# Two heads per step in the doubling of a delta rule's triangular inverse

## The edit

TensorE and VectorE take two indices per step. TensorE issues both first products, both second products, both turns (now four indices behind instead of three), and then two or three gate tiles together. VectorE masks two heads, expands up to two, and subtracts two. The number of gate tiles in the loop stays 38. The eight filler matmuls in the last two second products' steps become six in one. The places of some weight splits and gate activations in the orders of VectorE and ScalarE move by up to two steps.

```diff
@@ -1433,7 +1433,7 @@
         O_SPREAD = [(0, 0)] + [(4, n * width(TAIL)) for n in range(DNH - 1)]
 
         SPLIT_AT = (3, 6)
-        LOW_SPLITS = (9, 14, 17, 21, 25, 31)
+        LOW_SPLITS = (8, 12, 16, 20, 24, 30)
         ROW_PLACE = ((6, 256), (6, 128), (6, 0), (4, 0), (2, 0), (1, 0), (0, 0))
 
         def sub_row(k):
@@ -1445,7 +1445,7 @@
                 return bank[3][:, 512 - T:512]
             return bank[5 if d == 1 else 7][:, 0:T]
 
-        STEP_TILES = {n: 2 if (n - DNH) % 5 == 0 else 1 for n in range(DNH, LEVELS * DNH)}
+        STEP_TILES = dict(zip(range(DNH, LEVELS * DNH, 2), (2, 2, 2) + (3, 2, 3) * 3 + (2, 2, 2, 2)))
 
         def dn_bank(d, which):
             return bank[which + 4 * (d % 2)]
@@ -1650,20 +1650,26 @@
                 turn(n)
                 if n in (0, TURN_FIRST - 1):
                     gate_tiles(2)
-            for n in range(DNH, LEVELS * DNH + 4):
-                if n < LEVELS * DNH:
-                    x_of(n)
-                if n >= LEVELS * DNH and n - 2 < LEVELS * DNH:
+            for n in range(DNH, LEVELS * DNH + 4, 2):
+                two = (n, n + 1)
+                for i in two:
+                    if i < LEVELS * DNH:
+                        x_of(i)
+                if n == LEVELS * DNH:
                     pe.wait_ge(dn["d_in"], (LEVELS - 1) * DNH)
-                    keep_clock(4, 4)
-                if DNH <= n - 2 < LEVELS * DNH:
-                    update(n - 2)
-                if TURN_FIRST + n - DNH < DNH:
-                    turn(TURN_FIRST + n - DNH)
-                if DNH <= n - 3 < (LEVELS - 1) * DNH:
-                    turn(n - 3)
-                if turn_at(n) is not None:
-                    turn_values(turn_at(n))
+                    keep_clock(6, 4)
+                for i in two:
+                    if DNH <= i - 2 < LEVELS * DNH:
+                        update(i - 2)
+                for i in two:
+                    if TURN_FIRST + i - DNH < DNH:
+                        turn(TURN_FIRST + i - DNH)
+                for i in two:
+                    if DNH <= i - 4 < (LEVELS - 1) * DNH:
+                        turn(i - 4)
+                for i in two:
+                    if turn_at(i) is not None:
+                        turn_values(turn_at(i))
                 gate_tiles(STEP_TILES.get(n, 0))
 
             keep_clock(7, 4)
@@ -1896,8 +1902,8 @@
             st.settle()
             gate_silu(0)
             gate_silu(1)
-            silu_of = {1: 2, 10: 3, 16: 4, 23: 5, 30: 6}
-            split_of = {4: 1, 6: 2, 11: 3, 17: 4, 24: 5, 31: 6}
+            silu_of = {1: 2, 10: 3, 16: 4, 22: 5, 28: 6}
+            split_of = {4: 1, 6: 2, 11: 3, 17: 4, 23: 5, 29: 6}
             for n in range((LEVELS - 1) * DNH):
                 if n in silu_of:
                     gate_silu(silu_of[n])
@@ -2069,7 +2075,7 @@
                 nc.vector.tensor_tensor(full, own, blocks_of, ALU.mult).then_inc(dn["d"], 1)
             for n in range(TURN_FIRST + 1):
                 expand(n)
-            for n in range(DNH, LEVELS * DNH + 2):
+            def masked(n):
                 if n < LEVELS * DNH:
                     lv = n // DNH
                     dve.wait_ge(dn["clear"], lv)
@@ -2082,9 +2088,8 @@
                     else:
                         nc.vector.tensor_tensor(lower(by_chunk(x_slot(n)), lv), lower(by_chunk(bank[n % 2][0:C, 0:TP]), lv),
                                                 lower(masks, lv), ALU.mult).then_inc(dn["x_out"], 1)
-                if TURN_FIRST + 1 + n - DNH < DNH:
-                    expand(TURN_FIRST + 1 + n - DNH)
-
+
+            def subtracted(n):
                 if n > DNH + 1:
                     k, lv = n - 2, (n - 2) // DNH
                     dve.wait_ge(dn["dd"], k - DNH + 1)
@@ -2095,6 +2100,14 @@
                     else:
                         nc.vector.tensor_tensor(upper(by_chunk(d_tr[:, k % DNH, :]), lv), upper(by_chunk(d_tr[:, k % DNH, :]), lv),
                                                 upper(by_chunk(bank[2 + k % 2][0:C, 0:TP]), lv), ALU.subtract).then_inc(dn["d"], 1)
+            for n in range(DNH, LEVELS * DNH + 2, 2):
+                masked(n)
+                masked(n + 1)
+                for i in (n, n + 1):
+                    if TURN_FIRST + 1 + i - DNH < DNH:
+                        expand(TURN_FIRST + 1 + i - DNH)
+                subtracted(n)
+                subtracted(n + 1)
                 if n in LOW_SPLITS:
                     split_after(dve, split_lo, "w_dn_gate", LOW_SPLITS.index(n), 0)
             for c in range(NC):
```

## What the kernel has to compute

```python
proj = hp @ w_in
qkv, og, b_logit, a_logit = jnp.split(proj, [3 * DN_HD, 4 * DN_HD, 4 * DN_HD + H], axis=-1)
...
A = jnp.where(strict, kk * dec * bc[..., :, None], 0.0)
lhs = A + jnp.eye(C, dtype=jnp.float32)
rhs = jnp.concatenate([kc * (bc * jnp.exp(gc))[..., None], vc * bc[..., None]], axis=-1)
sol = lax.linalg.triangular_solve(lhs, rhs, left_side=True, lower=True, unit_diagonal=True)
...
O = rmsnorm(O, o_gain) * jax.nn.silu(og.reshape(B, Lp, H, Dh).astype(jnp.float32))
```

## The kernel as it stood

| what | value |
|---|---|
| median of 3 runs | 1183.3 us (1179.46 to 1184.72) |
| profiled execution: its own time, and its span | 1179.79 us, 1178.0 us |
| TensorE matmul busy | 1128.0 us, 96% of the span |
| VectorE busy | 810.1 us, 69% |
| ScalarE busy | 712.7 us, 60% |
| chain that ended last, by engine | PE 81%, DVE 10%, ACT 6%, issue 2% |
| granted TensorE clock over the span | 0.988 |

### One profiled run, no edit

How to read it: one execution, slowest core, us unless ns; L and a number is a source line. 1 busy time by engine, 2 the same in 40 slices (tenths; PEclk the granted TensorE clock), 3 DMA queues, 4 the chain that set the end, 5 groups by cost and what they waited for, 6 DMA issues and landing times.

```text
span 1178.0 us, 25237 instructions
## 1 busy us (share of the span) xinstructions
PE 1128.0 (96%) x9420; PEld 1030.4 (87%) x9420; DVE 810.1 (69%) x1567; ACT 712.7 (60%) x1459; POOL 82.3 (7%) x88
## 2 busy tenths in 40 slices
PE   5999999999999989999999999999999999899997
PEld 5888888899999979989888899999888998579985
DVE  5888884777774367886545568787467665757776
ACT  7776765566564448865435566666346777456663
POOL 0000000012110000002000011111000000210000
PEclk9999999899999989999999999999999999999999
DMA  7433324255546435540220426656644544354431
GB/s 267 130 110 115 132 90 144 69 171 172 170 146 189 133 96 176 158 135 19 84 65 9 144 73 216 220 187 203 197 153 141 184 142 161 125 176 132 142 126 54
DMA packets 48432, 163.60 MB, mean 139 GB/s; under 512 B 5376, under 2 KB 7808, under 8 KB 47840
## 3 DMA queue, kind: packets, MB, share of 16 engines
q1 hardware_dynamic: 48352, 162.50, 43.9%
HBM read 161.43 MB, written 1.05 MB: 138 GB/s over the span
## 4 chain that ended last, share of the span: by engine, by line
PE 81%; DVE 10%; ACT 6%; issue 2%; DMA 0%; SPq 0%; DVEq 0%; ACTq 0%
PE banks L402 18%; PE banks L403 17%; PE banks L404 17%; PE banks L2219 4%; PE banks L2220 4%; PE banks L2221 4%; DVE w_lo L385 2%; ACT w_hi L380 2%; PE banks L874 2%; PE banks L852 1%; PE banks L837 1%; PE banks L541 1%; PE banks L1647 1%; PE banks L834 1%; DVE m L574 1%
## 5 line engine op out<-in xcount | busy, mean ns | idle before, releaser
L385 DVE TENSOR_TENSOR w_lo<-raw,w_hi 128x1024 fp32r<-128x1024 f32 (+4 forms) x321 | 372.8, 1166 | 151.9 <-ACT w_hi L380 150.0
L402 PE MATMUL banks<-x_hi,w_hi 128*128 128x272 f32 (+2 forms) x1496 | 442.7, 296 | 6.0 <-DVE x_lo L554 2.1
L403 PE MATMUL banks<-x_lo,w_hi 128*128 128x272 f32 (+2 forms) x1496 | 428.2, 286 | 0.0
L404 PE MATMUL banks<-x_hi,w_lo 128*128 128x272 f32 (+2 forms) x1496 | 428.2, 286 | 0.0
L380 ACT ACTIVATE w_hi<-raw 128x1024 fp32r<-128x1024 f32 (+4 forms) x321 | 313.2, 980 | 91.7 <-PE banks L404 59.4
L402 PEld LDWEIGHTS banks<-x_hi,w_hi 128*128 128x128 f32 x1496 | 282.6, 189 | 17.1 <-issue 7.4
L403 PEld LDWEIGHTS banks<-x_lo,w_hi 128*128 128x128 f32 x1496 | 283.3, 189 | 0.3
L404 PEld LDWEIGHTS banks<-x_hi,w_lo 128*128 128x128 f32 x1496 | 283.0, 189 | 0.0
L1423 POOL TENSOR_TENSOR hid<-g_e,u_y 128x272 f32<-128x272 f32 (+1 forms) x44 | 49.4, 1123 | 529.8 <-ACT g_e L1367 529.8
L1393 DVE SCALAR_TENSOR_TENSOR g_y<-banks,par,g_y 128x271 f32<-128x271 f32 (+1 forms) x88 | 43.3, 492 | 44.4 <-ACT u_y L1360 38.8
L984 ACT ACTIVATE p_e<-s_m,mx 128x128 f32<-128x128 f32 (+3 forms) x112 | 47.7, 427 | 34.1 <-DVE mx L1123 24.6
(11 more groups left out here) (356 smaller groups left out, 1990.7 us busy)
## 6 DMA issues: line engine op xcount, KB each, us to landing
raw<-w_up SPq DMA_DIRECT2D x88, 512.0 KB, 4.7
raw<-w_attn SPq DMA_DIRECT2D x32, 512.0 KB, 4.6
raw<-w_dn SPq DMA_DIRECT2D x24, 512.0 KB, 3.6
raw<-w_moba SPq DMA_DIRECT2D x24, 512.0 KB, 3.7
raw<-w_down SPq DMA_DIRECT2D x22, 512.0 KB, 4.3
raw<-w_down SPq DMA_DIRECT2D x16, 384.0 KB, 3.1
raw<-w_mla SPq DMA_DIRECT2D x16, 384.0 KB, 3.2
raw<-w_down SPq DMA_DIRECT2D x16, 320.0 KB, 3.1
```

The lines of the kernel that those rows point to most:

```text
L385: nc.vector.tensor_tensor(w_lo[:, at, 0:wd], raw[:, at, 0:wd], w_hi[:, at, 0:wd].bitcast(F32), ALU.subtract).then_inc(lo_done, 1)
L402: nc.tensor.matmul(dst, hi, src[0][:, k, c0:c1], start=first, stop=False)
L403: nc.tensor.matmul(dst, hi, src[1][:, k, c0:c1], start=False, stop=False)
L404: return nc.tensor.matmul(dst, lo, src[0][:, k, c0:c1], start=False, stop=last)
```

## On the chip

About level: a run takes 0.33% less time than it did.

| what | before | changed |
|---|---|---|
| median, 22 runs each | 1183.82 us (1179.46 to 1189.25) | 1179.07 us (1176.38 to 1183.18) |
| ratio of the times | | 0.9967, 95% interval 0.9955 to 0.9980 |
| profiled execution: its own time | 1179.79 us | 1181.21 us |
| its span | 1178.0 us | 1179.4 us |
| mean granted clock in it | 0.988 | 0.986 |

The change makes the kernel 4.75 us faster by the medians and 3.9 us by the ratio; the interval says between 2.4 and 5.3 us. The one profiled pair points the other way by 1.4 us, so it can't be read by its spans. It has to be read stage by stage.

What follows compares the result with a forecast made beforehand. TensorE was taken to bound the doubling and what follows. Gains of 3.2, 1, 0.5 and 0.4 us make 5.1; less waits of 1.3 and 0.3, net 3.5 us, giving 1179.5 us, range 1175 to 1183.5.

Steps and rivals of the forecast that it cites:

- TensorE bounds the stage, so the price is the time between its issues: Doubling, about 557 to 606 us: TensorE has almost no idle time, so the order costs the time between two issues there.
- The 32 gate pieces become 16: 16 x 0.20 = 3.2 us: Doubling: going from gate products to small fp32 ones and back costs about 0.20 us per piece; gain 3.2 us.
- About 1 us for the step from second product to turn: Doubling: this change of tile happens once for two heads in 12 of 16 double steps; gain about 1 us.
- 0.5 between two turns: Doubling: the same kind of gain again between two turns, less sure, say 0.5 us.
- 0.4 at the end: End of the doubling: gain of 0.4 us, including two filler matmuls fewer, near 0.12 us each.
- the gross gain: Doubling: all gains on TensorE together, before new waits are taken off; 5.1 us.
- 1.3 us for the turns of heads 5 and 7, which wait for their expansion: Doubling: VectorE masks both heads before expanding the next, so these two turns wait; loss of 1.3 us for both.
- other new waits: Elsewhere in the doubling: few expected, since a whole double step lies between a turn and its copy's use; 0.3 us lost.
- ScalarE's copies come late in most double steps, 1186 us: Rival, doubling: copies reach TensorE late, 0.5 us wait in each of 16 double steps, 8 us; no chance of its own given.

## Review

### Why the prediction was right in its size and wrong in its reason

The prediction gave 1179.5 us, 3.5 us net off the doubling, with about 0.7 chance that the change stays within 0.5%. Measured were 1179.07 us, a ratio to before of 0.9967 (0.9955 to 0.9980), and 3.56 us off the doubling in the traces, where stalls without a releaser and a stretch at half clock are set apart.

**The main cause.** For the first and second products TensorE works in narrow tiles (32 rows or columns wide, at the last level up to 64), and for the turns and gate tiles between them it goes back to 96 or 128. The kernel before went into the narrow tiles and out again 34 times in the doubling, since it took one head's products at a time. The changed kernel does two heads' products in one visit, 17 times. The way out costs 0.09 us (the last product takes 0.29 instead of 0.20), the way in 0.10 from a gate matmul (0.22 instead of 0.12) or 0.14 from a turn (0.38 instead of 0.24). Two steps with three gate tiles took 2.94 us, the double step takes 2.69. With the waits that the change brings taken away again, the doubling was 4.9 us shorter than before, 0.29 for each visit saved; this includes the little that the gate pieces cost, and a larger saving at the last level.

Three runs carry it. With the gate tiles in as few pieces as in the change, but the products left one head at a time, the ratio to before was 0.9996: no gain. With the products in pairs and the gate tiles in 28 pieces instead of 16, twelve of them between two turns, the ratio was 0.9973 and the doubling only 0.30 us longer than in the changed kernel: the gain stayed. With turns put between the products, and every gate tile left where the change has it, 24 interruptions took back 5.65 us, and the ratio to before rose to 1.0013. The Trainium skill, in TensorEngine Tiling (Array Packing), under Key Properties, names a drain at each change of tiling mode. The rows agree with a cost at each change, and don't show what it consists of.

**"TensorE bounds the stage, so the price is the time between its issues": right.** The gains and losses named here are all differences of starts on TensorE.

**"The 32 gate pieces become 16: 16 x 0.20 = 3.2 us": this step failed.** It put the whole 0.20 us on a piece of gate tiles, as a change from the gate's fp32r matmuls to small fp32 ones. (In the stretch 31 pieces became 16.) With the pieces halved and the heads left one by one, the ratio was 0.9996 (0.9979 to 1.0012) and the doubling 0.45 us shorter, not 3.2: where a piece was gone, the turn ran straight into the next head's first product and took 0.38 us instead of 0.24. (The 0.45 us come from the last level, where this order joins two visits to the next ones.) A piece between two turns cost 0.04 us: its first matmul takes 0.21 instead of 0.12, and the turn behind it gives 0.05 back. The price belongs to entering and leaving the narrow tiles, and removing one neighbour only puts another there. That the number came out is luck: the change takes away pieces and visits in nearly the same number (15 and 17), so a price put on the wrong one gave the right sum. A reader who had taken the reason would have made the wrong half of the change.

**"About 1 us for the step from second product to turn, 0.5 between two turns, 0.4 at the end".** The first is the way out of the same visit, 0.09 us each in 12 double steps, so about 1 us: right. Two turns in a row saved nothing: 0.48 us for the pair, 0.23 to 0.24 for one. The end, from the first fillers to the recursion, took 2.55 us instead of 3.21, so it gave 0.66. For the level before the end the prediction had no term of its own: at the last level two steps with a gate tile each took 2.98 us and a double step 2.55, which saves 0.43 us, more than the 0.25 of the earlier levels. There the first and the second product use different narrow tiles, and two heads' products in pairs take 1.61 us instead of 1.84. Together the gross gain was near 4.9 us where 5.1 was said.

**"1.3 us for the turns of heads 5 and 7, which wait for their expansion": right.** The two waits are in the trace. They cost 1.39 us by the starts, and with all expansions ahead of the loop the doubling was 1.35 us shorter. For other new waits 0.3 us was set aside; the trace shows none.

**"ScalarE's copies come late in most double steps, 1186 us": it didn't happen.** No first or second product waits for ScalarE in the changed kernel's trace. A whole double step lay between.

**Not foreseen:** the profiled execution of the changed kernel was 1.4 us slower than that of the kernel before. In the doubling it had 2.35 us of stalls without a releaser, against 1.31, and 1.36 us lost at half clock, which left 1.16 us of the gain. From the recursion's first matmul to the end it took 2.4 us more (570.3 against 567.9). There its clock was at half for 3.4 us from 641.5 on, and for 6.8 us instead of 3.4 near 1031; the kernel before had 3.4 us more of it near 680. Only the medians of many runs showed the gain.

### What to carry to other kernels

On TensorE, count visits to narrow tiles, not pieces of this or that kind of work: a way in and out together cost 0.2 to 0.3 us here, so products that use the same narrow tiles belong together, and wide work, whether turn or projection, may be split between other wide work, at 0.04 us a piece here. Before a cost is put on an instruction, look at what its neighbour would cost in another neighbourhood: the same turn took 0.24 us before a gate matmul and 0.38 before a narrow product. When an order is widened to two heads on one engine, look at what another engine now does behind two items instead of one; here three expansions moved ahead of the loop gave 1.35 us in the trace.

### What the runs showed of the hardware

TensorE stalls in this stage with nothing in the profile that it waits for, and more in the kernels that take two heads' products without a break: 2.35, 2.19 and 1.84 us in these three, against 1.31, 1.04, 0.72 and 0.39 us in the other four, each from a single profile. The queue of instructions moves packets of 16 KB here (changed kernel, 568 to 582 us; kind, packets, MB, share):

```profile
q8 instruction: 3, 0.05, 1.4%
```

In the changed kernel one of them ran from 576.24 to 577.36 us, and the stall of 1.61 us began as it ended, at 577.30. In the kernel before one ran from 572.51 to 573.61, and the stall of 0.96 us began at 573.98. The other three stalls of the two kernels began 1.0 to 1.2 us after the end of such a packet, but other packets have none behind them. That small matmuls use up instructions faster than they come would fit, but no run tested it, and it stays open.

Behind the stall of 1.61 us the granted clock went from full (2.4 GHz) to half (1.2 GHz) for 3.4 us, though TensorE had been busy again for 1.2 us. In the kernels with stalls of 1.25 and 1.07 us at the same place it stayed at full. The fall is seen once in this stage, so what sets it isn't settled either.
